# A decoder layer's first stage: the expert-norm vector on another semaphore, a shorter wait for constants, one tile's squares on VectorE

## The diff under test

- The DMA of `g_ffn_r` counts on `wff_in` instead of `rows_in`; the waits on both are adjusted. The order of the issues stays.
- ScalarE's first wait is for five of the 29 constants that GpSimd makes (the fifth is `one_t`, the fourth `eps_t`); the wait for all stands before tile 2.
- ScalarE leaves out the square of tile 1. VectorE multiplies the tile with itself into `junk_dve` and sums that into the same column of `ssq`, ahead of its wait for the transposed gains.

```diff
+        junk_dve = view(CAT + D, D)
...
-            sp.dma_start(g_ffn_r[:, :].rearrange("p (q k) -> p q k", q=4), g_ffn_norm[0].rearrange("(q p k) -> p q k", q=4, p=P)).then_inc(rows_in, 16)
+            sp.dma_start(g_ffn_r[:, :].rearrange("p (q k) -> p q k", q=4), g_ffn_norm[0].rearrange("(q p k) -> p q k", q=4, p=P)).then_inc(wff_in, 16)
...
-            act.wait_ge(consts_set, N_CONSTS)
+            act.wait_ge(consts_set, 5)
...
                     src, m, c = NORM[n]
+                    if n == 1:
+                        continue
+                    if n == 2:
+                        act.wait_ge(consts_set, N_CONSTS)
                     act.wait_ge(tok_in[n], 16)
...
-            act.wait_ge(wff_in, 32)
+            act.wait_ge(wff_in, 48)
...
             dve.memset(ssq[:, :], 1.0).then_inc(ssq_clear, 1)
+            dve.wait_ge(tok_in[1], 16)
+            step(dve.tensor_tensor(junk_dve[:, :], NORM[1][0], NORM[1][0], ALU.mult))
+            dve.wait_ge(ssq_done, 1)
+            dve.tensor_reduce(ssq[:, 4:5], junk_dve[:, :], AX.X, ALU.add).then_inc(ssq_done, 1)
...
-            pe.wait_ge(rows_in, 160)
+            pe.wait_ge(rows_in, 144)
...
             def forget_strips():
-                pe.wait_ge(wff_in, 32)
+                pe.wait_ge(wff_in, 48)
```

## The computation

```python
xn = rms_norm(x, g_attn_norm)                  # 256 + 32 tokens
... = project(xn, w_in, ...)                   # one combined projection for three head groups
mk, mv = split(rms_norm(mem, g_mem) @ w_mkv)   # 256 memory tokens, 2 tiles of 128
h = x + merge_heads(fox_o, hgrn_o, hg, mem_o, g_hgrn_out, w_out)
y = h + hier_moe(rms_norm(h, g_ffn_norm), ...) # 32 experts, top 2

def rms_norm(x, g):
    return x * rsqrt(mean(x * x, axis=-1) + 1e-6) * g
```

## The kernel as it stood

| | before |
|---|---|
| time, median of 3 runs (lowest, highest) | 1897.77 us (1893.24, 1900.59) |
| the profiled execution: time, span | 1895.01 us, 1893.3 us |
| mean granted clock of TensorE | 0.896 |
| busy over the span: TensorE, VectorE, ScalarE, GpSimd | 1524.1, 431.8, 224.3, 77.4 us |
| busy of TensorE in 0 to 21.80 us, 21.80 to 28.70 us, 28.70 to 50.00 us | 0.34, 5.67, 20.99 us |
| busy of TensorE in 100 to 200 us, 700 to 800 us, 900 to 1893 us | 100.00, 94.94, 673.50 us |
| granted clock and DMA share in 900 to 1893 us | 0.82, 0.96 |

### One profiled run, no edit

The page is one execution under the profiler, slowest core; times in us unless marked ns, Lnnn a source line. Parts: engine busy times, 40 slices in busy tenths (PEclk is TensorE's granted clock), DMA queues, the critical chain, the costliest instruction groups (busy, mean ns, idle before and its releaser), DMA issues.

```text
span 1893.3 us, 23988 instructions
## 1 busy us (share of the span) xinstructions
PE 1524.1 (80%) x9517; PEld 896.7 (47%) x9517; DVE 431.8 (23%) x1128; ACT 224.3 (12%) x501; POOL 77.4 (4%) x141
## 2 busy tenths in 40 slices
PE   5999999999999999999758676576775767757656
PEld 4777777776777676677513132132321313213111
DVE  2206663542133343011301202002020020200202
ACT  3001111002322332111400000000000000000000
POOL 1000000210001222000000000000000000000000
PEclk9999999999999899999888888878887887878878
DMA  7443233431344998735399999999999999999996
GB/s 234 133 134 119 82 133 133 133 122 67 119 164 150 357 397 320 222 101 222 126 422 421 421 420 422 422 422 421 422 422 422 422 422 422 422 422 421 421 421 247
DMA packets 154907, 555.10 MB, mean 293 GB/s; under 512 B 16755, under 2 KB 86452, under 8 KB 104564
## 3 DMA queue, kind: packets, MB, share of 16 engines
q1 hardware_dynamic: 146564, 517.83, 69.4%
q0 software_dynamic: 8272, 36.25, 5.4%
HBM read 545.32 MB, written 8.72 MB: 293 GB/s over the span
## 4 chain that ended last, share of the span: by engine, by line
PE 57%; DMA 34%; SPq 3%; DVE 3%; ACT 2%; issue 1%; POOL 0%; DVEq 0%; ACTq 0%
PE PS L1655 20%; DMA arena<-in_w_up_e_dram 18%; DMA arena<-in_w_down_e_dram 9%; PE PS L2160 7%; PE PS L2107 5%; PE PS L2192 4%; PE PS L2139 4%; PE PS L2207 3%; DMA arena<-in_w_gate_e_dram 2%; PE PS L1979 2%; SPq L631 2%; DMA arena<-in_cache_mem_k_dram 2%; PE PS L1694 1%; PE PS L2039 1%; DMA arena<-in_cache_fox_k_dram 1%
## 5 line engine op out<-in xcount | busy, mean ns | idle before, releaser
L2160 PE MATMUL PS<-arena 128*32 128x512 f32 x2048 | 319.5, 771 | 227.0 <-DMA arena<-in_w_up_e_dram 149.8
L1655 PE MATMUL PS<-arena 128*128 128x288 f32 (+1 forms) x1728 | 444.8, 407 | 3.1 <-DVE arena L1131 1.3
L1655 PEld LDWEIGHTS PS<-arena 128*128 128x128 f32 x1728 | 322.1, 191 | 96.4 <-issue 20.5
L2160 PEld LDWEIGHTS PS<-arena 128*32 128x32 f32 x2048 | 78.8, 136 | 458.9 <-issue 183.8
L2192 PE MATMUL PS<-arena 128*32 128x512 f32 x1024 | 158.3, 780 | 75.1 <-DMA arena<-in_w_down_e_dram 75.1
L2107 PE MATMUL PS<-arena 128*128 128x288 f32 x512 | 128.1, 409 | 0.4 <-DVE arena L1419 0.4
L2192 PEld LDWEIGHTS PS<-arena 128*32 128x32 f32 x1024 | 38.0, 138 | 188.5 <-issue 99.7
L1572 DVE TENSOR_TENSOR arena<-arena,PS 128x512 f32<-128x512 f32 x8 | 5.5, 688 | 516.2 <-PE PS L2160 516.2
L2107 PEld LDWEIGHTS PS<-arena 128*128 128x128 f32 x512 | 96.0, 190 | 31.4 <-issue 5.5
L2139 PEld LDWEIGHTS PS<-arena 128*128 128x128 f32 x768 | 89.0, 195 | 9.7 <-issue 7.5
L2139 PE MATMUL PS<-arena 128*128 128x128 f32 x768 | 91.5, 280 | 2.0 <-ACT arena L1060 2.0
(11 more groups left out here) (340 smaller groups left out, 1085.7 us busy)
## 6 DMA issues: line engine op xcount, KB each, us to landing
arena<-in_w_gate_e_dram SPq DMA_DIRECT2D x128, 1024.0 KB, 17.6
arena<-in_w_up_e_dram SPq DMA_DIRECT2D x128, 1024.0 KB, 20.4
arena<-in_w_down_e_dram SPq DMA_DIRECT2D x128, 1024.0 KB, 18.5
arena<-in_cache_fox_k_dram SPq DMA_DIRECT2D x64, 384.0 KB, 8.9
arena<-in_cache_fox_v_dram POOLq DMA_DIRECT2D x64, 384.0 KB, 6.8
arena<-in_w_in_dram SPq DMA_DIRECT2D x6, 3072.0 KB, 10.8
arena<-in_w_out_dram SPq DMA_DIRECT2D x8, 2048.0 KB, 8.5
arena<-in_w_in_dram SPq DMA_DIRECT2D x7, 2048.0 KB, 11.0
```

The costliest lines, as they stand in the source:

```text
L1655: last = pe.matmul(PS[0:m, bank, 0:w], wt[:, k, c:c + m], rhs[:, k, :], start=(k == 0), stop=(k == KC - 1))
L2160: last = pe.matmul(PS[x * SLOTS:(x + 1) * SLOTS, which, :], xgT[:, kk, x * SLOTS:(x + 1) * SLOTS], wt[:, k, :], start=(kk == 0), stop=(kk ...
```

## A guess before measuring

TensorE's start was taken to wait for the slow DMA of g_ffn_r; transposes at 15.9 instead of 21.83 save 5.9 us, 1897.8 - 5.9 = 1891.9. Predicted 1891.8 us, 8 times in 10 between 1887.0 and 1896.5.

## On the chip

Run time stayed within half a per cent, down by 0.28%.

| | before | after |
|---|---|---|
| time, median of 16 runs each (lowest, highest) | 1897.32 us (1893.24, 1902.40) | 1892.22 us (1888.11, 1897.46) |
| ratio, 95% interval | | 0.9972, 0.9963 to 0.9981 |
| the profiled execution: time, span | 1895.01, 1893.3 us | 1895.31, 1893.7 us |
| mean granted clock of TensorE | 0.896 | 0.886 |
| busy over the span: TensorE, VectorE, ScalarE, GpSimd | 1524.1, 431.8, 224.3, 77.4 us | 1538.6, 435.4, 222.4, 77.7 us |

The change saves 0.28%: 0.0028 * 1897.3 = 5.3 us, with an interval of 3.6 to 7.0.

The account below looks back on a forecast made before the run.

Parts of the forecast that it names:

- What ends last then: Before the first projections: VectorE's squares of the second memory tile end at about 13.3 us, transposes begin at about 15.9, not 21.83.
- The rival that the rows land with the weights at 18.6: At the kernel's start: gain rows land only with the weights, saving under 1 us, 1897 us; one chance in ten.
- VectorE's price: Second memory tile on VectorE: a product and a reduction of 2048 columns, 2.2 to 2.8 us each, until about 13.3.
- The sum: Start of the tile transposes: 21.83 - 15.9 = 5.9 us saved, so 1897.8 - 5.9 = 1891.9 us.
- Does the shift reach the end?: First projections to expert stage: TensorE almost fully busy until the decode, so the earlier start should travel through.
- The way to slower: Over the 750 us TensorE bounds: earlier dense start costs 0.02 of granted clock, 15 us against 6 saved, 1907 us.

## Afterwards

### Why the prediction was right

**The cause.** The first transpose waited until 18.90 us for the DMA of an 8 KB vector that it doesn't read, only because that DMA counted on the same semaphore as the gain rows that it does read. With the vector's semaphore and the waits on it changed, and nothing else, the kernel took 1891.96 us against 1898.13 of the kernel before, ratio 0.9966 (0.9956 to 0.9976); with everything else of the change and the vector back on the old semaphore it took 1897.37, ratio 0.9993 (0.9981 to 1.0006). So the semaphore is the whole measurable gain of the change (0.9972, 0.9963 to 0.9981).

**What ends last then.** The prediction said that the gain rows, issued ahead of the weights, would be there in time, and that VectorE's new operations would set the copy of the gains at 13.3 us and the transposes at 15.9. The rows were there at 9.83, the copy started at 13.09 and the transposes at 15.62. The rival that the rows land with the weights at 18.6 falls with the 9.83. The Trainium skill, DMA: Bandwidth & Descriptors, section on queues, rings and completion order, states that each DMA engine takes the descriptors of a ring in order, though completions need not be in order; the traces agree, with the rows, issued up to 5.38 us, complete by 9.83 in the kernel after and the small vector, issued right behind the weights, only at 18.90 in the kernel before. Whether its place behind the weights makes the vector late, or its own layout, was not tested; issuing it alone took 5.00 us, from 5.75 us on, in the kernel before.

**VectorE's price.** The product and the reduction of 2048 columns were put at 2.2 to 2.8 us each; four times a 0.69 us operation of 512 columns gives the upper end, and no row was named for the lower. Both took 2.29, near the lower end. The Trainium skill, VectorE: DVE Perf Modes, section on the TRN2 errata, gives (N+151)/0.96 ns for a float32 tensor_tensor, 2291 ns for 2048 columns; the trace agrees with 2.29 us.

**What the prediction left unsaid.** It put the copy behind VectorE's squares and so described the path rightly, but it did not ask where the path would be without them. ScalarE's old chain, two squares and the roots, would have let VectorE scale the first tile at 14.24 us, seen in the kernel with only the semaphore moved, against 14.19 with the whole change. The shorter wait for constants gave 0.92 us and VectorE's squares took 0.87 back: with the semaphore and the shorter wait, but the squares left on ScalarE, the scaling started at 13.32, and the kernel took 1891.11, ratio 0.9963 (0.9950 to 0.9977), not to be told apart from the whole change.

**The sum.** 5.9 us were forecast at the start; 6.16 were found there (projections at 22.60 instead of 28.76), and 5.3 in time with an interval of 3.6 to 7.0, which holds both. The forecast was 1891.8 and the median 1892.22.

**Does the shift reach the end?** The prediction argued this from TensorE being full until the decode and the expert stage starting whenever it is reached. In six traces the time from the first projection to the decode is 578.8 to 580.4 us, with starts from 22.09 to 35.90, and the expert stage lasts 955.1 to 956.7. Between the two, from the decode's start to the experts, single executions took 329.1 to 334.9 us, and that didn't follow the start. With the first projections held back to 35.90 us, so that they ended 16.05 us later, the kernel took 15.6 us longer than after the change; that the two lie so close may in part be chance, as the medians leave some 3 us open and the decode's scores began 13.10 us later in the one trace of it. The way to slower, that an earlier dense start costs granted clock, did not come: from 60 to 600 us the granted clock was 0.99 in all six traces, and the stretch up to the decode kept its length.

### What to carry to other kernels

A semaphore that counts several loads is as late as the slowest of them: look in the trace which load releases the first wait, and ask whether the waiting instruction reads it. After such a fix find the next thing that ends last before work is shifted between engines; here VectorE, with the squares, scaled the first tile only 0.05 us earlier than ScalarE's old chain allowed, and 0.87 us later than that chain allowed with the shorter wait for constants, so the shift bought nothing. And when two profiles have the same span although the medians differ, cut the span at a few instants that both have, and see in which stretch the runs of one kernel scatter.

### What the runs showed of the hardware that was not expected

- Around the decode, where TensorE waits again and again, its granted clock differed from execution to execution: 1.00 over the first 64 matmuls of the output projection in the kernel before (15.79 us) and 0.85 in the kernel after (18.59 us). 2.8 us, half the gain of the change, hang on that in one execution. Just ahead of the decode's scores 36 transposes took 4.12 us at a granted clock of 1.00 in one trace and 5.51 to 6.98 us in the five others, 6.83 at 0.63 in the kernel after.
- After an idle stretch of 13.91 us, with the second block of weights waited for, the granted clock was 0.50 from 35.90 to 40 us, the 1.2 GHz level, and 1.00 again from 42 us, and 96 matmuls cost 2.75 us more than in any of the other five traces, all of which have 20.99 us.
- The 32 transposes of the memory tiles took 5.67 to 6.58 us in the six traces, with VectorE's copies at about 0.69 us in all of them; that spread of 0.9 us is as large as what the second and the third part of the change did each. The granted clock was 1.00 over them in all six, so it isn't the clock; the cause stays open.
